# GpSimd issues the first gathers of cached pages ahead of the copy of the finished keys, from eight chunks short of the keys' last chunk on

## The chip, the cores and the metric

The kernel runs as one launch on 8 cores of one Trainium2 chip. Each core takes part of the prompt's rows and up to two of the decode requests. No core waits for another, so the launch is as long as its slowest core. The metric is device microseconds of that core, median of several runs.

## What is computed

One layer of a hybrid decoder: 512 prompt tokens, and 8 requests of 4 new tokens with 2048 cached positions each. Cut to what the change touches:

```python
q, k, v, u, g_attn, g_pool = in_proj(x, ...)             # q and k are normalised by head
k_past = cache_k[l][page_table].reshape(b_s, past_len, N_HEADS, HEAD_DIM)
v_past = cache_v[l][page_table].reshape(b_s, past_len, N_HEADS, HEAD_DIM)
o_attn = stick_breaking(q, concat(k_past, k), concat(v_past, v), sb_bias, pos_s, k_pos_s)
merged = sigmoid(g_attn) * (o_attn @ w_attn_proj) + sigmoid(g_pool) * pool_branch(u)
x = x + merged @ w_out
x = x + (silu(gate) * up) @ w_down                       # SwiGLU of the normalised x
k_new, v_new, pool_new are outputs as well
```

All weights are fp32, 512 KB per chunk. They are streamed once through each core.

## The kernel before, in words

**The weight stream.** `STREAM` (line 84) is a list of 444 chunks, each `KC` = 2 tiles of 128 rows by 512 columns (512 KB). Its head mixes two kinds. Chunks of kind "key/value" make the keys and values of every token that the core's rows may attend to: two blocks of 8 chunks for the keys (the last of them is chunk 82), then two for the values (chunks 88 to 109 and 110 to 119). "Own" chunks make what only the core's own rows need. In the second key block there are 5 own chunks after each key chunk, in the first value block 2, and in the second none. `K_END` = 87 is the last chunk ahead of the values. TensorE takes the chunks in order (`key_value_chunk`, lines 846 to 852 and, for own chunks, 817 and 891), and adds one to the semaphore `used` after each.

**The ring.** SyncE issues one DMA per chunk, in order (`load`, line 769). Each waits until the chunk that last held the same place in SBUF has been used. `ring()` (line 239) plans the places: each has a span of chunks in which weights may lie there, as `(-1, K_END)`. The places "early" (under the buffers of the cached pages and of the scores) and "more" (under further page buffers) hold weights until `K_END` and pages after that. Behind `K_END` the ring is therefore short: on core 7, chunks 60 to 83 are each loaded into the place of the chunk 20 before, chunks from 95 on into the place of the chunk 8 before, until attention sets other buffers free.

**The cached pages.** A cache part is a pair of pages. For each part GpSimd issues two indirect DMAs for keys (`cache_k` into `kc`, `kc_more`, `kc_b`) and two for values (`cache_v` into `vc`, ...), in `gather`, line 1840; one moves 128 rows of 4 KB. Line 993 (`score`) multiplies the queries with a part's keys, line 1054 (`apply_cache`) the weights with its values. `K_PAGES` and `V_PAGES` places are filled at the start; each later gather waits until the part that held the place has been scored or applied. What each core has:

| core | role | requests | gathers at the start |
|---|---|---|---|
| 0 | many | 1 | 8 |
| 1, 6 | few3, few4 | 1 | 8 |
| 2, 4 | few1, few2 | 2 | 12 |
| 3, 5 | few6, few7 | 0 | none |
| 7 | few5 | 1 | 6 |

**GpSimd's queue.** In this order it holds: sums and memsets, a small copy of the state, a wait until the keys are finished (`keys_made`), the copy of the core's own keys to `k_out` (line 1848), the DMA of it to `k_new` (line 1850), a wait for `n_turned` and `k_stored`, the load of `u_ext` (line 1855), a wait for `index_steps` and for `used` to reach `K_END + 1`, the gathers of the start, and then the later gathers and the stores, by tick. A tick is the clock of the plan: one per own chunk, four per value chunk. Scores begin at tick 99 (`AT_FIRST`), which is inside the first value block.

Of the kernel before, what the change touches and what calls it, by code (L numbers as in the profile page):

```python
# [88 lines left out]
KV_LAST = [STREAM.index((KV, i, KV_CHUNKS - 1)) for i in range(KV_BLOCKS)]  # L89

K_END = STREAM.index((KV, 2, 0)) - 1
# [38 lines left out]
QUERIES_AT = [END[KV_LAST[0]] + 10, END[KV_LAST[0]] + 13]  # L130
Q_ROOT, Q_TURN = 2, 4
AT_FIRST = END[KV_LAST[1]] + 17

APPLY_HALF = [END[KV_LAST[2]] + 7, END[KV_LAST[3]] + 6]
APPLY_NEW, TURN_S = END[KV_LAST[3]] + 7, END[KV_LAST[3]] + 9
# [12 lines left out]
IN_PAGES, IN_V = 5, 4  # L148
# [5 lines left out]
class Role:  # L154
# [5 lines left out]
    def __init__(s, name, own, seq, requests, halves, every, held, raw, parts, ahead, ahead_v):  # L160
# [47 lines left out]
        s.AT = {unit: u for u, unit in enumerate(s.AT_ORDER)}  # L208
        s.SCORE_AFTER = [AT_FIRST + int(every * u) for u in range(s.AT_UNITS)]

# [14 lines left out]
        s.UNITS = len(s.UNITS_AT)  # L225
        assert s.UNITS_AT[-1][2] + Q_TURN < min(AT_FIRST, U_TURN_AFTER[0])
        s.ring()
# [11 lines left out]
    def ring(s):  # L239

        always = PLACES

        def x_free(at):
            tiles = [kt for half in range(2) for kt in range(KD)
                     if at < (half * KD + kt + 1) * 4 * s.X_WIDTH and (half * KD + kt) * 4 * s.X_WIDTH < at + 4 * KC * COL]
            return STREAM.index((KV, KV_BLOCKS - 1, max(tiles, default=0) // KC))


        behind = lambda tick: PLACE_OF[tick] + (not s.within(tick))
        scored = lambda kind, part: behind(s.SCORE_AFTER[s.AT[kind, part]])  # L250
        turned = lambda kind, part: behind(s.SCORE_AFTER[s.AT[kind, part]] + TURN_W)
        keys_used = [scored(PROMPT, s.P_UNITS // 2 * 2 - 1 - n) for n in (2, 0)]
        values_used = [behind(tick) for tick in s.APPLY_HALF]
        pages_used = [scored(CACHE, s.CACHES - 1), behind(s.APPLIED_LAST)] if s.REQ else [-1, -1]
        samples_turned = turned(CACHE, s.CACHES - 1) if s.REQ else turned(PROMPT, s.P_UNITS - 1)
        pooled = PLACE_OF[POOLED_AT]
        s.GP_IN_FROM = LAST[B_GATE_POOL]
        s.X_OWN_FROM, s.H_FROM, s.PSC_FROM = min(T_AFTER), LAST[B_OUT], KV_LAST[-1] + (s.REQ > 1) if s.HALVES else behind(s.APPLIED_LAST)
        base = [(-1, always)] * s.RAW
        if s.HALVES and not s.REQ:  # L260
            base = [(-1, always)] * (s.RAW - BASE_LATE) + [(K_END, always)] * BASE_LATE
        if s.HALVES:
            spans = {
                "base": base,

                "early": [(-1, K_END) if s.REQ else (K_END, always)] * (IN_PAGES - 1) + [(-1, K_END)] + [(KV_LAST[0], K_END)] * IN_V + [(-1, s.GP_IN_FROM - 1)],
                "parts": [(KV_LAST[-1], always)] * s.PARTS,

                "x": ([(x_free(j * X_PLACE), (s.X_OWN_FROM if j < 2 else s.H_FROM) - 1) for j in range(4)]
                      + [(-1 if (8 + j) * X_PLACE >= s.X_END else  # L270
                          max(x_free((8 + j) * X_PLACE), pages_used[1], samples_turned) if s.COMPACT else x_free((8 + j) * X_PLACE),
                          always) for j in range(4)]),
                "pages": ([(pages_used[0], always)] * 2 + [(pages_used[1], always)] * 2 if s.REQ else []) + [(turned(PROMPT, s.P_UNITS - 1), always)],

                "pool": [(pooled, LAST[B_ATTN] - 1), (pooled, LAST[B_OUT] - 1), (pooled, always)],
                "soft": [(samples_turned, always)],

                "kT": ([(keys_used[1], min(T_AFTER) - 1), (keys_used[1], LAST[B_OUT] - 1)] if s.COMPACT else
                       [(values_used[1], min(T_AFTER) - 1), (values_used[1], LAST[B_OUT] - 1)] + [(n, always) for n in keys_used]),
                "v": [(values_used[half], always) for half in range(2) for _ in range(2 - s.COMPACT)],  # L280
                "hold": [(n, always) for n in values_used] + [(-1, always)] * 2 if s.COMPACT else [],
                "vs": [(behind(APPLY_NEW), always)],
                "q": [(scored(PROMPT, s.P_UNITS - 1), always), (LAST[B_POOL - 1], always)],

                "spare": [(-1, s.PSC_FROM - 1)] * s.SPARE,
                "more": [(-1, K_END)] * s.PAGE_PLACES,
            }

            pairs = [(-1, always)] * s.PARTS + [(K_END, KV_LAST[2] - 1)]
        else:  # L290
            spans = {
                "base": base,

                "early": [(-1, KV_LAST[-1])] * 2 + [(-1, LAST[B_OUT] - 1)] * 2 + [(-1, PLACE_OF[TURN_S] - 1)] * 2,

                "late": [(LAST[B_POOL - 1], always)] * 3 + [(s.AT_FREE, always)] * 3,
            }
            pairs = [(-1, always)] * s.PARTS
        raws = [span for group in spans.values() for span in group]
        s.GROUP = [name for name, group in spans.items() for _ in group]  # L300
        s.INDEX = [k for group in spans.values() for k in range(len(group))]
        s.SLOTS = len(raws)
        raw_read, pair_read = ([start for start, _ in spans] for spans in (raws, pairs))
        s.SLOT, s.HELD_BY, s.TIMES, times = {}, {}, {}, [0] * s.SLOTS
        s.PAIR, s.PAIR_BEFORE, s.SPLIT = {}, {}, {}
        for n in range(PLACES):
            slot = min((k for k in range(s.SLOTS) if n <= raws[k][1]), key=lambda k: (raw_read[k], k))
            assert raw_read[slot] < n
            s.SLOT[n], s.HELD_BY[n] = slot, raw_read[slot]
            times[slot] += 1  # L310
            s.TIMES[n] = times[slot]
            raw_read[slot] = n
            if s.split(n):
                s.SPLIT[n] = len(s.SPLIT)
                s.PAIR[n] = min((k for k in range(len(pairs)) if n <= pairs[k][1]), key=lambda k: (pair_read[k], k))
                s.PAIR_BEFORE[n] = pair_read[s.PAIR[n]]
                pair_read[s.PAIR[n]] = n

        split_in = lambda n: max(n - (s.AHEAD if n <= K_END else s.AHEAD_V), s.PAIR_BEFORE[n] + 1, 0)
        s.SPLIT_IN = [[n for n in s.SPLIT if split_in(n) == place] for place in range(PLACES)]  # L320
        s.PREPARED_IN = [sorted({*s.SPLIT_IN[n], *range(n + s.AHEAD if n else 0, n + s.AHEAD + 1)}) for n in range(PLACES)]
        after = lambda place: min((n for n in range(PLACES) if s.HELD_BY[n] >= place), default=PLACES)
        s.PSC_AT = after(s.PSC_FROM)
        s.X_OWN_AT = after(s.X_OWN_FROM)
# [291 lines left out]
def build(nc, a, o):  # L616
    with ExitStack() as ctx, nc.psum_tensor("ps", [P, 8, COL], F32) as ps:
# [24 lines left out]
        hi_made, lo_made, used = sem("hi_made"), sem("lo_made"), sem("used")  # L642
# [5 lines left out]
        index_steps = sem("index_steps")  # L648
# [38 lines left out]
        def programs(s):  # L687
            mem = Memory(nc, s, shared)
# [1115 lines left out]
            def gpsimd(pool):  # L1804
# [32 lines left out]
                def gather(cache, index, of_keys, part):  # L1837
                    for j in range(GP):
                        i = part % s.REQ * NPAGE + part // s.REQ * GP + j
                        pool.indirect_dma_start(pages_of(part, of_keys)[:, j, :], None, a[cache],  # L1840
                                                bass.IndirectOffsetOnAxis(index[:, i:i + 1], 0)).then_inc(
                                                    (k_gathered(part) if of_keys else v_gathered(part))[0], 16)

                for q in range(s.REQ):
                    pool.dma_start(o["state_kept"][q * (HIST - NT):(q + 1) * (HIST - NT), :],
                                   a["state"][q * HIST + NT:(q + 1) * HIST, :]).then_inc(stored, 16)
                pool.wait_ge(*keys_made)
                nc.gpsimd.tensor_copy(mem.k_out[:, :, :], mem.kT[:, :, 0:s.ROWS]).then_inc(k_copied, 1)
                pool.wait_ge(k_copied, 1)
# [21 lines left out]
                    values = mem.vs[0:s.NS, :].rearrange("p (i c) -> p i c", i=2) if s.HALVES else mem.v[0:s.NS, :, 0, :]  # L1871
                    pool.dma_start(o["v_new"][s.OWN:s.ROWS, :].rearrange("p (i c) -> p i c", i=2), values).then_inc(stored, 16)

                if s.REQ:
                    pool.wait_ge(index_steps, 7)
                    pool.wait_ge(used, K_END + 1)
                for part in range(s.K_PAGES):
                    gather("cache_k", mem.index_k, True, part)
                for part in range(s.V_PAGES):
                    gather("cache_v", mem.index_v, False, part)  # L1880
                for t in range(AT_FIRST, END[-1] + 1):
                    if t == POOLED_AT:
                        store_u()
                    for u in s.at_step(t, 1):
                        kind, part = s.AT_ORDER[u]
# [3 lines left out]
                    if t - 1 in s.APPLY_CACHE:  # L1889
                        part = s.APPLY_CACHE.index(t - 1)  # L1890
# [162 lines left out]
```

## Time and profile before

| | us |
|---|---|
| median of 3 runs | 826.08 |
| lowest and highest | 823.75 and 829.24 |
| the profiled execution, its own time | 823.44 |
| its span, slowest core (7) | 821.6 |
| spans of cores 0 to 7 | 798.4, 806.9, 818.9, 796.9, 819.5, 818.3, 806.9, 821.6 |

The profiled execution's time is 1.8 us above its span. On core 7 TensorE is busy for 77% of the span, and hardly any other engine half as long; the DMA engines are busy all the time but for a stretch from about 160 to 300 us. The times of the page are from the start of the span. PE is TensorE, DVE VectorE, ACT ScalarE, POOL GpSimd, SP SyncE.

### The profile page before, as it was taken

The page shows a single profiled execution, that of the slowest core. Times are in us where ns is not written, and L with a number is a line of the kernel's source. Part 1 is how long each engine was busy: PE and PEld are TensorE (multiplying, and loading weights), DVE is VectorE, ACT ScalarE, POOL GpSimd, SP SyncE. Part 2 cuts the span into 40 slices and gives each one's busy share as a digit, 9 for nine tenths or more (in the row PEclk, how much of TensorE's full clock was granted, in tenths as well). Part 3 has the DMA queues.
Part 4 walks back from the last instruction along what each step waited for, and adds up shares of the span by engine and source line. Part 5 has one row for each costly group of instructions (what it writes and reads, how often), then busy time and mean ns, then how long its engine had stood idle before and what let it go on. Part 6 is the DMA issues. An engine that isn't in the chain of part 4 may idle for free.

```text
span 821.6 us, 7695 instructions; the slowest of 8 cores (796.9 to 821.6 us)
## 1 busy us (share of the span) xinstructions
PE 636.4 (77%) x3031; PEld 280.2 (34%) x3031; DVE 217.7 (27%) x310; ACT 176.4 (21%) x307; POOL 67.2 (8%) x79
## 2 busy tenths in 40 slices
PE   2789989997788988977976676676776676667676
PEld 2455565656556767522321111111111111111111
DVE  2721761268356664252120101101101010000000
ACT  3511331144345643241120100001100000000000
POOL 3620000003233230000000000000000000000000
PEclk9999999999789999999999999999999999999999
DMA  7999999955859789999999999999999999999996
GB/s 224 310 340 321 341 321 340 326 192 156 299 184 335 244 281 354 338 324 314 345 332 331 333 333 324 342 327 341 322 339 328 328 332 332 330 324 348 327 347 261
DMA packets 70852, 256.19 MB, mean 312 GB/s; under 512 B 8285, under 2 KB 8285, under 8 KB 70672
## 3 DMA queue, kind: packets, MB, share of 16 engines
q1 hardware_dynamic: 65856, 238.05, 87.3%
q0 software_dynamic: 4944, 17.49, 6.4%
q8 instruction: 28, 0.46, 0.2%
q14 instruction: 24, 0.20, 0.1%
HBM read 254.38 MB, written 1.17 MB: 311 GB/s over the span
## 4 chain that ended last, share of the span: by engine, by line
DMA 56%; PE 27%; DVE 8%; ACT 3%; issue 3%; SPq 2%; POOL 0%; DVEq 0%; ACTq 0%; POOLq 0%
DMA few_raw<-weights 48%; PE ps L852 11%; PE ps L891 9%; DMA raw_first<-weights 5%; DMA few_x_own<-x_own 3%; PE ps L817 2%; DVE few_lane L1505 2%; DVE few_w_lo L1435 2%; ACT few_w_hi L1137 1%; DMA few_kc<-cache_k,few_index_k 1%; PE ps L1054 1%; PE ps L993 1%; SPq L1910 1%; SPq L784 1%; SPq L791 1%
## 5 line engine op out<-in xcount | busy, mean ns | idle before, releaser
L891 PE MATMUL ps<-few_raw,few_h_x 128*64 128x512 f32 x580 | 156.3, 622 | 65.6 <-DMA few_raw<-weights 64.8
L852 PE MATMUL ps<-few_xb_hi,few_w_hi 128*128 128x388 f32 x256 | 98.1, 383 | 21.3 <-DVE few_w_lo L1435 21.3
L891 PE MATMUL ps<-few_raw,few_act_x 128*64 128x512 f32 x292 | 78.7, 618 | 34.0 <-DMA few_raw<-weights 33.9
L891 PEld LDWEIGHTS ps<-few_raw,few_h_x 128*64 128x64 f32 x580 | 29.8, 135 | 183.3 <-DMA few_raw<-weights 178.5
L852 PE MATMUL ps<-few_xb_hi,few_w_lo 128*128 128x388 f32 x256 | 90.2, 353 | 0.0
L852 PE MATMUL ps<-few_xb_lo,few_w_hi 128*128 128x388 f32 x256 | 90.1, 352 | 0.0
L852 PEld LDWEIGHTS ps<-few_xb_hi,few_w_hi 128*128 128x128 f32 x256 | 51.0, 199 | 38.5 <-DVE few_w_lo L1435 24.7
L891 PE MATMUL ps<-few_raw,few_xq 128*64 128x512 f32 x232 | 55.3, 601 | 2.6 <-POOL few_xq L1810 1.9
L852 PEld LDWEIGHTS ps<-few_xb_lo,few_w_hi 128*128 128x128 f32 x256 | 51.1, 200 | 1.6
L852 PEld LDWEIGHTS ps<-few_xb_hi,few_w_lo 128*128 128x128 f32 x256 | 50.7, 198 | 0.0
L891 PEld LDWEIGHTS ps<-few_raw,few_act_x 128*64 128x64 f32 x292 | 14.4, 134 | 97.6 <-DMA few_raw<-weights 97.6
L891 PE MATMUL ps<-raw_first,few_h_x 128*64 128x512 f32 x124 | 33.3, 615 | 13.0 <-DMA raw_first<-weights 12.9
L1527 DVE TENSOR_TENSOR few_silu<-ps,few_silu 64x512 f32<-64x512 f32 x15 | 10.2, 682 | 120.4 <-ACT few_silu L1185 120.4
L1527 DVE TENSOR_TENSOR few_hid<-ps,few_hid 64x512 f32<-64x512 f32 x11 | 7.5, 683 | 129.5 <-ACT few_hid L1185 129.5
L1435 DVE TENSOR_TENSOR few_w_lo<-raw_first,few_w_hi 128x1024 fp32r<-128x1024 f32 x22 | 27.7, 1260 | 40.4 <-ACT few_w_hi L1137 40.4
L1435 DVE TENSOR_TENSOR few_w_lo<-few_raw,few_w_hi 128x1024 fp32r<-128x1024 f32 x19 | 24.0, 1265 | 50.0 <-ACT few_w_hi L1137 50.0
L1519 DVE TENSOR_TENSOR few_h<-ps,few_h 64x512 f32<-64x512 f32 x4 | 2.7, 683 | 128.0 <-PE ps L891 128.0
L1185 ACT ACTIVATE few_hid<-ps 64x512 f32<-64x512 f32 x11 | 6.5, 593 | 113.8 <-PE ps L891 113.8
L1185 ACT ACTIVATE few_y<-ps 64x512 f32<-64x512 f32 x4 | 2.4, 594 | 125.9 <-PE ps L891 125.9
L1137 ACT CAST few_w_hi<-few_raw 128x1024 fp32r<-128x1024 f32 x19 | 19.7, 1042 | 45.0 <-DMA few_raw<-weights 39.5
L1137 ACT CAST few_w_hi<-raw_first 128x1024 fp32r<-128x1024 f32 x22 | 22.9, 1043 | 28.5 <-DMA raw_first<-weights 17.9
L891 PE MATMUL ps<-few_raw,few_mix_x 128*64 128x512 f32 x108 | 26.5, 632 | 0.0
(205 smaller groups left out, 617.9 us busy)
## 6 DMA issues: line engine op xcount, KB each, us to landing
few_raw<-weights SPq DMA_DIRECT2D x342, 512.0 KB, 18.7
raw_first<-weights SPq DMA_DIRECT2D x102, 512.0 KB, 18.3
x_raw<-xT SPq DMA_DIRECT2D x6, 388.0 KB, 10.3
x_raw<-xT SPq DMA_DIRECT2D x1, 776.0 KB, 8.1
few_psc<-pool_scale SPq DMA_DIRECT2D x1, 512.0 KB, 9.9
few_x_own<-x_own SPq DMA_DIRECT2D x1, 512.0 KB, 23.9
y<-few_y SPq DMA_DIRECT2D x4, 128.0 KB, 12.4
few_const<-const SPq DMA_DIRECT2D x1, 404.5 KB, 5.2
```

Source lines behind the costliest of these rows:

```text
L784: sp.dma_start(raw(n)[:, :, :].rearrange("p k c -> p (k c)"), a["weights"][n]).then_inc(loaded[s.SLOT[n]], 16)
L791: sp.dma_start(mem.x_raw[:, rest], a["xT"][:, rest]).then_inc(x_in[i], 16)
L817: mm = nc.tensor.matmul(out, x, w[:, k, :], start=start and i == 0, stop=stop and i == 2)
L852: mm = nc.tensor.matmul(ps[:, b, 0:s.TOK], w[:, k, cols], x, start=kt == 0 and part == 0, stop=kt == KD - 1 and part == 2)
L891: mm = nc.tensor.matmul(bank(i)[k * s.ROWS:(k + 1) * s.ROWS, :], operand(i)[:, at, 0:s.ROWS], raw(n)[:, k, :], start=j == 0, stop=kt >= BL ...
L993: mm = nc.tensor.matmul(z[at:at + 32, :], mem.qs[s.request_of(u)][:, p, :], keys, start=p < 4, stop=p >= 4)
L1054: mm = nc.tensor.matmul(S[at:at + 32, :], mem.samples[part % s.REQ][2][:, b * P + at:b * P + at + 32], values[:, :, j * P:(j + 1) * P], st ...
L1137: nc.scalar.copy(hi(n)[:, :, :], raw(n)[:, :, :]).then_inc(hi_made, 1)
L1185: nc.scalar.activation(to, bank(i)[rows, :], ACT.Copy, scale=scale).then_inc(*((low_kept, 1) if s.HALVES else (bank_free[BANK_OF[i]], 1)))
L1435: nc.vector.tensor_tensor(lo(n)[:, :, :], raw(n)[:, :, :], hi(n)[:, :, :].bitcast(F32), ALU.subtract).then_inc(lo_made, 1)
L1505: nc.vector.reciprocal(inv, inv).then_inc(k_normed, 1)
L1527: op = nc.vector.tensor_tensor(to, src, to, ALU.add)
```

## The change

The gathers of the start move up in GpSimd's queue, ahead of the wait for the finished keys, and now wait for `used` to reach `PAGES_FROM + 1` = 80 instead of `K_END + 1` = 88. So that the pages' buffers are free by then, the plan takes the places under them out of the weights' ring after chunk `PAGES_FROM` = 79. On core 7 these are 6 places (4 "early", 2 "more"); worked out by the rule in `ring()`, chunks 82 to 87 then go into the place of the chunk 14 before (19 or 20 without the change), and chunks 92 to 95 into the place of the chunk 11 before (15 to 8 without it); from 96 to 135 nothing differs. On core 2, chunk 94 goes into the place of the chunk 11 before instead of 21, and chunks 88 to 93 of the one 20 before instead of 21.

```diff
+PAGES_FROM = K_END - 8
@@ ring()
-                "early": [(-1, K_END) if s.REQ else (K_END, always)] * (IN_PAGES - 1) + [(-1, K_END)] + ...
+                "early": [(-1, PAGES_FROM) if s.REQ else (K_END, always)] * (IN_PAGES - 1) + [(-1, K_END)] + ...
-                "more": [(-1, K_END)] * s.PAGE_PLACES,
+                "more": [(-1, PAGES_FROM)] * s.PAGE_PLACES,
@@ gpsimd()
+                if s.REQ:
+                    pool.wait_ge(index_steps, 7)
+                    pool.wait_ge(used, PAGES_FROM + 1)
+                for part in range(s.K_PAGES):
+                    gather("cache_k", mem.index_k, True, part)
+                for part in range(s.V_PAGES):
+                    gather("cache_v", mem.index_v, False, part)
+
                 pool.wait_ge(*keys_made)
                 nc.gpsimd.tensor_copy(mem.k_out[:, :, :], mem.kT[:, :, 0:s.ROWS]).then_inc(k_copied, 1)
...
-                if s.REQ:
-                    pool.wait_ge(index_steps, 7)
-                    pool.wait_ge(used, K_END + 1)
-                for part in range(s.K_PAGES):
-                    gather("cache_k", mem.index_k, True, part)
-                for part in range(s.V_PAGES):
-                    gather("cache_v", mem.index_v, False, part)
```

GpSimd's queue on core 7 (role few5), from the end of its memsets on, before:

```order
L1834 MEMSET few5_qblk_1177 128x1024
L1845 DMA state_kept<-state 16x704
L1848 COPY few5_k_out_1198<-few5_kT_1118 128x512
L1850 DMA k_new<-few5_k_out_1198 128x512
L1855 DMA few5_u_ext_1203<-state_turned 128x8x15
L1840 DMA few5_kc_1146<-cache_k,few5_index_k_1171 128x1024 x2
L1840 DMA few5_kc_more_1226<-cache_k,few5_index_k_1171 128x1024 x2
L1840 DMA few5_vc_1147<-cache_v,few5_index_v_1172 128x1024 x2
```

The same place after the change (lines are 1 to 9 higher there):

```order
L1835 MEMSET few5_qblk_1177 128x1024
L1846 DMA state_kept<-state 16x704
L1841 DMA few5_kc_1146<-cache_k,few5_index_k_1171 128x1024 x2
L1841 DMA few5_kc_more_1226<-cache_k,few5_index_k_1171 128x1024 x2
L1841 DMA few5_vc_1147<-cache_v,few5_index_v_1172 128x1024 x2
L1857 COPY few5_k_out_1198<-few5_kT_1118 128x512
L1859 DMA k_new<-few5_k_out_1198 128x512
L1864 DMA few5_u_ext_1203<-state_turned 128x8x15
```

Six gathers stand ahead of the keys' copy now; the copy, its store and the load of `u_ext` stand behind them. On core 2 (role few1, two requests) the same place holds twelve gathers after the change:

```order
L1841 DMA few1_kc_400<-cache_k,few1_index_k_425 128x1024 x2
L1841 DMA few1_kc_b_480<-cache_k,few1_index_k_425 128x1024 x2
L1841 DMA few1_kc_more_487<-cache_k,few1_index_k_425 128x1024 x2
L1841 DMA few1_vc_401<-cache_v,few1_index_v_426 128x1024 x2
L1841 DMA few1_vc_b_481<-cache_v,few1_index_v_426 128x1024 x2
L1841 DMA few1_vc_more_488<-cache_v,few1_index_v_426 128x1024 x2
L1857 COPY few1_k_out_456<-few1_kT_370 128x512
L1859 DMA k_new<-few1_k_out_456 128x512
L1864 DMA few1_u_ext_461<-state_turned 128x8x15 x2
```

No gather was added or dropped; they went up past the keys' copy, its store, the loads of `u_ext` and the waits ahead of these. Cores 3 and 5 hold no pages (`s.REQ` is 0), and neither their queues nor their ring change.

## Rows read from the trace of the kernel before

**Rows 1.** Cores: span in us and mean granted TensorE clock.
```profile
core 2: 818.9 us, clock 0.947
...
core 4: 819.5 us, clock 0.952
core 5: 818.3 us, clock 0.984
...
core 7: 821.6 us, clock 0.972
```

**Rows 2.** Stretches, core 7: busy us of five engines, granted clock, DMA share, GB/s.
```profile
160.00:180.00 20.00, 19.70 (x93) 12.30 (x90) 12.26 (x12) 7.20 (x11) 0.00 (x0) 1.00 0.59 193
180.00:200.00 20.00, 16.27 (x93) 12.64 (x92) 16.12 (x18) 10.05 (x15) 3.06 (x3) 1.00 0.48 168
...
300.00:320.00 20.00, 16.64 (x130) 12.92 (x129) 11.17 (x20) 10.77 (x21) 2.51 (x3) 0.97 1.01 354
...
400.00:700.00 300.00, 215.30 (x848) 45.63 (x846) 27.00 (x41) 30.57 (x53) 0.00 (x0) 0.99 1.00 332
```

**Rows 3.** Chain that ended last, core 7: start us, us, what.
```profile
200.17 2.09 POOL few_kc L1840
...
202.53 8.76 DMA few_kc<-cache_k,few_index_k
```

**Rows 4.** Who waited for whom, TensorE, core 7, 160 to 330 us.
```profile
PE ps L993 <- DMA few_kc<-cache_k,few_index_k: 8.6, 1, 8.6
PE ps L1054 <- DVE few_z_s L1594: 6.1, 3, 2.8
```

**Rows 5.** Stretches, core 7, columns as in rows 2.
```profile
202.80:211.40 8.60, 0.06 (x1) 0.70 0.95 315
211.40:222.00 10.60, 10.58 (x53) 0.76 0.76 255
```

**Rows 6.** Timelines, core 7: start us, us, engine, line, instructions, idle before.
```profile
157.99 4.51 PE L891 MATMUL ps<-few_raw,few_xq 128*64 128x512 f32 x20
192.66 1.53 POOL L1848 COPY few_k_out<-few_kT 128x512 f32<-128x512 f32 x1 [145.84 <-DVE few_kT L1508]
```

**Rows 7.** Groups of GpSimd by line, core 7.
```profile
L1840 POOL DMA_INDIRECT few_vc<-cache_v,few_index_v x16 | 16.8, 1052 | 32.4 <-PE ps L1054 29.4 <-issue 3.0
```

**Rows 8.** DMA issues of core 7, 120 to 145 us: count, KB each, us to landing.
```profile
few_raw<-weights SPq DMA_DIRECT2D x14, 512.0 KB, 17.1
```

**Rows 9.** Stretches, core 2, columns as in rows 2.
```profile
140.00:160.00 20.00, 16.82 (x82) 9.47 (x81) 8.57 (x17) 6.40 (x10) 0.00 (x0) 0.91 1.01 348
160.00:180.00 20.00, 16.20 (x101) 12.27 (x102) 15.34 (x23) 11.12 (x20) 3.79 (x4) 0.80 0.74 257
180.00:200.00 20.00, 9.70 (x62) 5.92 (x61) 7.34 (x16) 5.04 (x13) 15.29 (x15) 0.68 0.90 298
200.00:220.00 20.00, 15.68 (x118) 9.13 (x118) 11.60 (x21) 13.47 (x33) 8.71 (x9) 0.91 1.03 410
```

**Rows 10.** Timeline of TensorE, core 2.
```profile
141.20 4.51 PE L891 MATMUL ps<-few_raw,few_xq 128*64 128x512 f32 x20
148.34 0.63 PE L846 MATMUL ps<-few_xb,few_w_hi 128*128 128x312 f32 x1 [2.63 <-DVE few_w_lo L1435]
```

**Rows 11.** Chain that ended last, core 2.
```profile
128.91 17.05 DMA few_raw<-weights
```

**Rows 12.** Who waited for whom, TensorE, 160 to 330 us: core 2, then core 4.
```profile
PE ps L993 <- DMA few_kc<-cache_k,few_index_k: 10.7, 2, 9.2
PE ps L993 <- DMA few_kc<-cache_k,few_index_k: 10.5, 2, 6.4
```

**Rows 13.** Stretches, core 5, columns as in rows 2.
```profile
160.00:180.00 20.00, 20.00 (x88) 11.43 (x86) 3.13 (x3) 2.69 (x3) 0.00 (x0) 1.00 0.82 311
...
400.00:700.00 300.00, 217.71 (x864) 46.52 (x862) 27.00 (x41) 30.57 (x53) 0.00 (x0) 1.00 1.00 334
```

More of the change, by code:

```diff
@@ L264, in ring @@
                 "base": base,
-                "early": [(-1, K_END) if s.REQ else (K_END, always)] * (IN_PAGES - 1) + [(-1, K_END)] + [(KV_LAST[0], K_END)] * IN_V + [(-1, s.GP_IN_FROM - 1)],
+                "early": [(-1, PAGES_FROM) if s.REQ else (K_END, always)] * (IN_PAGES - 1) + [(-1, K_END)] + [(KV_LAST[0], K_END)] * IN_V + [(-1, s.GP_IN_FROM - 1)],
                 "parts": [(KV_LAST[-1], always)] * s.PARTS,
```

## The prediction, made before the changed kernel was run

> **What bounds the kernel now.** I read the spans of the cores first, because the launch is as long as its slowest core. Four cores end close together: core 7 at 821.6 us, core 4 at 819.5, core 2 at 818.9 and core 5 at 818.3 [rows 1]. Core 5 holds no pages: the change alters neither its queues nor its ring. That is the most important reading here, and it comes before any look at the gathers.
>
> Then the busy time by stretches, to see where time can be won at all. On core 7, from 300 us on, the DMA share is 1.00 and TensorE has idle time: 215.30 of 300 us busy from 400 to 700 [rows 2]. There the weights set the pace, at 332 GB/s, and what remains to be loaded at 300 us fixes the end. Before that there is a hole: the DMA engines are busy for 0.59 of 160 to 180 us and 0.48 of 180 to 200 us, while TensorE is busy for 19.70 of the first 20 us [rows 2]. In this stage the ring is short, so a load is issued only when TensorE has used a chunk. A microsecond by which TensorE gets sooner through this stage lets all later loads start a microsecond sooner, and the end comes as much sooner.
>
> Then the chain, for what holds TensorE there. GpSimd starts the first gather at 200.17 us, and the transfer behind the second one takes 8.76 us [rows 3]. TensorE waits 8.6 us for it, once [rows 4]. The gathers come so late because GpSimd's queue holds the copy of the keys ahead of them, and that copy starts at 192.66 us after 145.84 us of idling [rows 6].
>
> **What the change moves, on core 7.** Chunks 77 to 81 are the 20 matmuls from 157.99 us, 4.51 us long [rows 6]; chunk 79 is the third of five, so `used` reaches 80 at about 157.99 + 3/5 x 4.51 = 160.7 us. Six gathers at 1.05 us each [rows 7], with 0.27 us between two, take 6 x 1.32 = 7.9 us of GpSimd, which did nothing then. So the last is issued by 168.6 us, and with 8.76 us to land [rows 3] all are there by 177.4 us. The first score of a page would start at 202.8 us. The margin is 25 us, so GpSimd's and the DMAs' own times are hidden whatever they come to.
>
> What it takes away: the wait of 8.6 us. What it takes away beside it: the clock. In the wait the granted clock is 0.70, and in the 10.6 us behind it 0.76, with TensorE busy for 10.58 of them; 0.76 means that about half of that stretch runs at 1.2 GHz and the rest at 2.4 [rows 5]. At the full clock the work takes 10.6 x 0.76 = 8.1 us, so 2.5 us more. Together 11.1 us. The ends for the clock are 0 (another wait has put it down by then) and 2.5; I take 2.5.
>
> What it costs: the ring loses 6 places eight chunks sooner, which leaves 14 of 20. A load takes 17.1 us to land [rows 8], and at 332 GB/s one of 512 KB moves in 524/332 = 1.58 us, so some 11 of the 20 are in flight and 9 have landed. With 14 places 5 are still in flight behind these 9, and TensorE waits for none. The gathers add 6 x 1.58 = 9.5 us of DMA time between 160.7 and 180, where 0.41 x 20 = 8.2 us are idle, and 0.52 x 20 = 10.4 us in the 20 us after that [rows 2]. I cost this at nothing; if that cover were gone it is 9.5 us of late weights. The keys' copy is issued as before, since GpSimd is through with the gathers 24 us ahead of it. Sum for core 7: 821.6 - 11.1 = 810.5 us, and at the worst end 821.6 - 11.1 + 9.5 = 820.0 us.
>
> **The same on cores 2 and 4.** Here the waits for pages are 10.7 us and 10.5 us [rows 12]. But the place of landing is a bad one. Core 2 is DMA-bound in the key stage: a transfer that lands at 128.91 + 17.05 = 145.96 us [rows 11] is split and then used at 148.34 us, after TensorE has waited 2.63 us for it [rows 10]. `used` reaches 80 at about 141.20 + 3/5 x 4.51 = 143.9 us [rows 10]. Twelve gathers then join a queue full of weights that TensorE is waiting for. At 348 GB/s [rows 9] a chunk moves in 1.51 us, so the weights behind may be late by anything from 0 (the gathers only fill idle time) to 12 x 1.51 = 18.1 us (the gathers go wholly first). No row shows the two queues in this stage. The nearest is core 2 at 200 to 220 us, with both at work and 410 GB/s in sum [rows 9], which says that neither stood still; I take the middle, 9.0 us. Then core 2 gets 10.7 - 9.0 = 1.7 us, and ends at 817.2 us; core 4 gets 1.5 us and ends at 818.0 us. The idle share of the DMA engines bounds this too: on core 2 it is 0.26 x 20 + 0.10 x 20 = 7.2 us from 160 to 200 us [rows 9], and filling it is what the gain must be paid from.
>
> The Trainium skill has a rule for this (DMA: Bandwidth & Descriptors, "Queues, rings and completion order"): each DMA engine takes turns between the queues that have work, a packet at a time. Worked out from it, as an estimate: each queue gets half of 410 GB/s, a chunk of weights needs 2.56 us, and the sixth chunk behind the one that lands at 145.96 us is 6 x (2.56 - 1.51) = 6.3 us late, by which core 2 would end at 818.9 - 10.7 + 6.3 = 814.5 us. It speaks against the change in its first 20 us, and by this price it loses less than the wait gives.
>
> **The sum.** After the change the slowest core is core 5, at 818.3 us. The launch is 1.8 us above the span of its slowest core (823.44 against 821.6), so 820.1 us against 823.44: 3.3 us less. The median of the runs shown is 826.08 us, 2.6 us above the profiled execution; on that scale the forecast is 826.1 - 3.3 = 822.8 us. Of the 11.1 us that core 7 wins, 7.8 are lost on the fact that it isn't the only late core.
>
> **The rivals.**
> *Weights starved.* On cores 2 and 4 the twelve gathers go first, all 18.1 us of them, while TensorE waits for weights. For it: the wait for weights at 146 us [rows 10, 11]. Against it: the 410 GB/s with both at work. Core 2 would end at 818.9 + 18.1 - 10.7 = 826.3 us and the launch at 828.1, that is 4.7 us slower than before, 830.8 us on the median's scale. It decides from the point where the weights are late by more than 10.7 + (821.6 - 818.9) = 13.4 us.
> *The wait is handed on.* On core 7 the scores of the sample wait for VectorE and ScalarE as well: the longest other wait is 6.1 us, line 1054 behind `few_z_s` [rows 4]. What TensorE wins, these chains may take back, since the wait for pages gave them slack. If 8 of the 11.1 us go this way, or the 9.5 us of DMA time are not covered, core 7 ends between 818.5 and 820.0 us and the launch between 820.3 and 821.8 us; on the median's scale 823 to 824.5. This is hard to tell from the forecast, as core 5 covers it.
> *Core 5 isn't the floor.* The runs without a profile may have core 7 later against core 5 than this one: then as much as the whole 11.1 us counts, 815 us. For it: the median lies 2.6 us above the profiled execution, and nothing says on which core. Against it: core 5's TensorE is busy for all of 160 to 180 us and its DMA share is 1.00 from 400 to 700 us, at 334 GB/s as on core 7 [rows 2, 13], so nothing makes it faster.
> *The change doesn't do what it says.* A gather could wait for something else at 160.7 us. The index is made early (`CONST_AT` = 3), so I hold this for small; the time would be the old one, 826.
>
> **How the numbers follow.** Chances: forecast 0.60, handed on 0.17, weights starved 0.11, core 5 no floor 0.09, nothing happens 0.03. A measurement of this kernel can tell about 1% from no change. 1% faster than 826.1 is 817.8 us: only the case without the floor reaches it, and not in all of it, 0.07. 1% slower is 834.4 us: the starved case has its centre at 830.8 and reaches this only if the late start costs clock as well, 0.06. The rest, 0.87, is within 1%. The range of 8 in 10 goes from 817.5 us, inside the case without a floor, to 829.0 us, short of the starved case's centre.
>
> **What would show it.** Right: core 5 is the slowest or within 2 us of it at 818 us; on core 7 gathers begin near 161 us, line 993 no longer waits for `few_kc`, the DMA share from 160 to 200 us rises from 0.54 to above 0.7, and its span is 9 to 12 us shorter; on cores 2 and 4 waits for split weights between 146 and 165 us grow by 4 to 12 us. Wrong: a span of core 5 that moves by over 2 us, core 2 or 4 above 822 us, or a new wait of 6 us or more on core 7 between 200 and 300 us.

## The result, and the profile after

The changed kernel takes 820.42 us (median of 10 runs) where the kernel before takes 823.97 us (10 runs on the same chip). The ratio is 0.9951, with a 95% interval of 0.9933 to 0.997: faster by half a per cent. The forecast was 0.996 (3.3 us off 826.1). Its profiled execution takes 817.74 us, 1.8 us above the span of its slowest core. In some executions of any of these kernels the cores of one die show a lower granted clock and end later, and the ratios, the medians of the cores' spans and the counts of slowest cores here and below leave these out.

The spans of the cores, with the granted clock, are the first thing to put beside [rows 1]:

```profile
core 0: 807.9 us, clock 0.959
...
core 2: 814.8 us, clock 0.939
...
core 4: 815.0 us, clock 0.951
core 5: 815.9 us, clock 0.989
...
core 7: 810.1 us, clock 0.979
```

Core 7 went from 821.6 to 810.1 us, 11.5 us sooner. Cores 2 and 4 won 4.1 and 4.5 us, and cores 1 and 6, now at 802.3 and 801.6, won 4.6 and 5.3 (both had 806.9). Core 5, which has no pages, is the slowest now; it and core 3, which has none either, both ended 2.4 us sooner, so a span can move by that much without any change to its core's program. And core 0 lost 9.5 us (798.4 to 807.9), which nobody sees in the launch's time as it still ends 8 us ahead of the last.

The same stretch of core 7 as in [rows 2] (busy us of TensorE, its weight loads, VectorE, ScalarE and GpSimd, then granted clock, DMA share, GB/s):

```profile
160.00:180.00 20.00, 19.70 (x94) 12.30 (x91) 12.03 (x12) 7.24 (x11) 6.54 (x6) 1.00 0.98 305
```

From 160 to 180 us the DMA share is 0.98 where it was 0.59, with TensorE as busy as before (19.70 us both times); in the next 20 us it is 0.59 where it was 0.48. The gathers lie in time that was idle. The timeline of GpSimd on core 7, and behind it the first score of a page on TensorE (start us, us, engine, line, what), answer to [rows 6] and [rows 3]:

```profile
161.93 1.03 POOL L1841 DMA_INDIRECT few_kc<-cache_k,few_index_k  x1 [116.84 <-PE ps L892]
...
192.88 1.54 POOL L1857 COPY few_k_out<-few_kT 128x512 f32<-128x512 f32 x1 [23.05 <-DVE few_kT L1509]
...
203.05 1.07 PE L994 MATMUL ps<-few_kc,few_qs 128*32 128x256 f32 x16
```

The first gather starts 38 us sooner than before (200.17), and the copy of the keys starts as it did (192.66). The score started at 211.42 us before and took 1.93 us, so TensorE is 8.4 us ahead there. In the waits of TensorE on core 7, line 994 no longer has an entry for `few_kc`; the longest is this (us in total, times, longest), which had 6.1 us in three waits [rows 4]:

```profile
PE ps L1055 <- DVE few_z_s L1595: 4.9, 2, 2.8
```

The other side shows on the cores whose weights were late already. The chain that ended last on core 0, before and then after (start us, us, what):

```profile
130.68 18.14 DMA many_raw<-weights
```

```profile
127.04 19.14 DMA many_raw<-weights
...
150.46 31.87 DMA many_raw<-weights
```

One load of weights takes 31.87 us after the change; the load ahead of it in the chain took 19.14, that is 12.7 us less. In those 31.87 us the two DMA queues moved this (packets, MB, share of the 16 engines; q1 is SyncE's queue, q0 GpSimd's):

```profile
q1 hardware_dynamic: 1640, 5.96, 60.6%
q0 software_dynamic: 1232, 4.59, 40.4%
```

The 4.59 MB are the eight gathers (8 x 0.524 MB) and the store of the keys (0.39 MB). The gathers alone are 12.7 us at the 330 GB/s that this core moved from 160 to 180 us. They did not go first, for weights moved beside them all the time, but by the time this load landed all of their bytes had gone by. On core 0 the DMA engines had no idle time to give, as the same stretch of before and then of after shows:

```profile
160.00:180.00 20.00, 15.57 (x80) 10.19 (x78) 12.84 (x20) 13.77 (x19) 10.55 (x10) 0.91 1.00 347
```

```profile
160.00:180.00 20.00, 12.93 (x41) 7.45 (x39) 7.35 (x6) 7.24 (x9) 1.53 (x2) 0.81 1.01 330
```

The DMA share is 1.0 both times. TensorE is busy for 12.93 instead of 15.57 us from 160 to 180 us, and its granted clock is 0.81 instead of 0.91.

### The profile page after: what moved, and what is told of

Same layout as the page of the kernel before. It is cut to its first block, busy times and chain, and to the rows that moved or that the text cites. A ratio compares the mean times of both kernels' runs of the same rounds, so it can differ in the third digit from the quotient of the medians.

```text
span 815.9 us, 6937 instructions; the slowest of 8 cores (794.5 to 815.9 us)
## 1 busy us (share of the span) xinstructions
PE 651.6 (80%) x2770; PEld 273.4 (34%) x2770; DVE 215.2 (26%) x242; ACT 168.4 (21%) x247; POOL 37.2 (5%) x42
## 4 chain that ended last, share of the span: by engine, by line
DMA 50%; PE 30%; DVE 10%; ACT 4%; POOL 3%; issue 2%; SPq 1%; DVEq 0%; ACTq 0%; POOLq 0%
DMA few_raw<-weights 40%; PE ps L853 15%; PE ps L892 12%; DMA raw_first<-weights 9%; DVE few_lane L1506 3%; DVE few_w_lo L1436 2%; POOL few_total L1815 2%; DMA x_raw<-xT 1%; PE ps L818 1%; ACT few_w_hi L1138 1%; DVE few_sum_p L1619 1%; DVE few_kT L1509 1%; POOL few_xq L1811 1%; PE ps L1029 0%; ACT few_soft L1270 0%
## 5 line engine op out<-in xcount | busy, mean ns | idle before, releaser
L853 PE MATMUL ps<-few_xb_hi,few_w_hi 128*128 128x512 f32 x256 | 108.6, 424 | 18.0 <-DVE few_w_lo L1436 18.0
L853 PE MATMUL ps<-few_xb_lo,few_w_hi 128*128 128x512 f32 x256 | 102.4, 400 | 0.0
L853 PE MATMUL ps<-few_xb_hi,few_w_lo 128*128 128x512 f32 x256 | 102.3, 400 | 0.0
L853 PEld LDWEIGHTS ps<-few_xb_hi,few_w_hi 128*128 128x128 f32 x256 | 48.9, 191 | 43.4 <-DVE few_w_lo L1436 23.7
L853 PEld LDWEIGHTS ps<-few_xb_lo,few_w_hi 128*128 128x128 f32 x256 | 49.1, 192 | 12.3 <-issue 1.9
L853 PEld LDWEIGHTS ps<-few_xb_hi,few_w_lo 128*128 128x128 f32 x256 | 48.9, 191 | 11.9
L1528 DVE TENSOR_TENSOR few_silu<-ps,few_silu 64x512 f32<-64x512 f32 x15 | 10.2, 682 | 118.8 <-ACT few_silu L1186 118.8
L892 PE MATMUL ps<-few_raw,few_xq 128*64 128x512 f32 x172 | 41.3, 599 | 0.0
L892 PE MATMUL ps<-raw_first,few_xq 128*64 128x512 f32 x148 | 37.0, 615 | 5.1 <-POOL few_xq L1811 5.1
L892 PE MATMUL ps<-raw_first,few_h_x 128*64 128x512 f32 x112 | 30.1, 616 | 11.6 <-DMA raw_first<-weights 11.4
```

The costliest lines, as they stand in the source:

```text
L853: mm = nc.tensor.matmul(ps[:, b, 0:s.TOK], w[:, k, cols], x, start=kt == 0 and part == 0, stop=kt == KD - 1 and part == 2)
L892: mm = nc.tensor.matmul(bank(i)[k * s.ROWS:(k + 1) * s.ROWS, :], operand(i)[:, at, 0:s.ROWS], raw(n)[:, k, :], start=j == 0, stop=kt >= BL ...
L1528: op = nc.vector.tensor_tensor(to, src, to, ALU.add)
```

## The experiments

Each was timed against the kernel before on the chip it ran on. The first four share a chip on which the kernel before took 830.96 us. The next four share another with 826.28 us, and the last two a third with 824.35 us. Since the launch shows only its slowest core, the table gives what each core won or lost against before, in us: the difference of the medians of its span over the runs of both kernels. For cores that an experiment doesn't touch it shows how far such a difference wanders: mostly 2 us, up to 2.9. A gain depends on the chip as well: the cores other than 5 run the changed kernel in e6_floor_lifted and in e4_after_again, and core 4 wins 4.9 us in the one and 9.3 in the other. So rows are best compared within a chip.

| | ratio (95%) | 0 | 1 | 2 | 3 | 4 | 5 | 6 | 7 |
|---|---|---|---|---|---|---|---|---|---|
| e1_order_only | 0.9963 (0.9936 to 0.9991) | -0.4 | -9.7 | -3.6 | -0.8 | -1.6 | -1.1 | -6.9 | -7.5 |
| e2_ring_only | 0.9993 (0.9972 to 1.0014) | -0.7 | -0.5 | +1.1 | -1.5 | 0.0 | +0.6 | -0.5 | -2.0 |
| e3_core7_only | 0.9979 (0.9947 to 1.001) | +0.2 | +2.0 | +1.3 | -0.5 | -0.7 | -2.6 | -0.6 | -5.3 |
| e6_floor_lifted | 0.9937 (0.9912 to 0.9963) | +8.1 | -11.9 | -3.2 | -1.0 | -4.9 | -22.3 | -7.9 | -8.4 |
| e4_after_again | 0.9935 (0.9912 to 0.9957) | +9.0 | -3.4 | -6.0 | -0.2 | -9.3 | -2.0 | -6.3 | -5.3 |
| e5_keys_only | 0.9959 (0.9931 to 0.9987) | +4.3 | -3.0 | -3.3 | 0.0 | -4.9 | -2.1 | -4.4 | -6.6 |
| e7_order_history_late | 0.9942 (0.9918 to 0.9967) | +1.6 | -9.6 | -4.2 | -1.6 | -12.6 | -2.9 | -6.3 | -9.6 |
| e8_history_late | 0.9949 (0.9924 to 0.9974) | +9.1 | -3.7 | -4.7 | -0.5 | -7.9 | -2.0 | -7.9 | -8.8 |
| e9_late_floor_lifted | 0.9916 (0.9884 to 0.9948) | +0.9 | -10.7 | -4.8 | +1.0 | -7.5 | -21.5 | -8.5 | -9.3 |

**e1_order_only: the place in the queue without the head start.**

```diff
-PAGES_FROM = K_END - 8
+PAGES_FROM = K_END
```

> The gathers stand ahead of the keys' copy in GpSimd's queue as in the changed kernel, but wait for all 88 chunks, and the ring of weights is that of before. Theory A (the place in the queue held the gathers up; the eight chunks' head start is not needed and only takes DMA time from late weights): core 7 has a margin of 25 us in the changed kernel, so it still ends near 810 us, with no wait of line 993 for few_kc; core 0, which the early gathers cost 9.5 us (798.4 to 807.9), is back at 797 to 800 us; cores 2 and 4 end at 811 to 815 us; core 5 stays at 816 to 819 us, so the launch is at a ratio of 0.995 to before (0.993 to 0.998). Theory B (the head start matters): core 7 keeps 3 us or more of its wait for few_kc and ends at 814 to 819 us, cores 2 and 4 at 816 us or later.

Core 7 wins 7.5 us and no longer waits for the first page, and core 0 is back where it was (-0.4). In the changed kernel on the same chip (e6_floor_lifted, but for core 5) core 7 wins 8.4 us and core 0 loses 8.1. So the place in the queue is what held the gathers up, and the head start is what core 0 pays for. Theory A missed cores 2 and 4, though: 3.6 and 1.6 us instead of some 4 to 8, where the changed kernel has 3.2 and 4.9 on this chip. GpSimd's timeline on core 4 says why:

```profile
169.61 0.61 POOL L1859 DMA_DIRECT2D k_new<-few_k_out  x1 [0.30 <-POOL few_k_out L1857]
194.85 1.82 POOL L1864 DMA_DIRECT2D few_u_ext<-state_turned  x2 [24.63 <-DMA k_new<-few_k_out]
```

GpSimd issues the store of the keys at 169.61 us, right behind twelve gathers in its own DMA queue, and then stands still for 24.63 us until it has landed. The gathers of later pages are behind this wait, the next of them at 196.98 us. TensorE pays for it (us in total, times, longest):

```profile
PE ps L994 <- DMA few_kc<-cache_k,few_index_k: 5.3, 1, 5.3
```

The moved step was moved past a store whose landing GpSimd waits for. The changed kernel has the same wait, 11.6 us long on core 2 where it was 3.9:

```profile
POOL few_u_ext L1864 <- DMA k_new<-few_k_out: 11.6, 1, 11.6
```

**e2_ring_only: the shorter ring without the earlier gathers.** The two spans in `ring()` as changed, the gathers where they were.

```diff
-"more": [(-1, K_END)] * s.PAGE_PLACES,
+"more": [(-1, PAGES_FROM)] * s.PAGE_PLACES,
... and the same in "early"
```

> The places are taken out of the weights' ring after chunk 79 as in the changed kernel, but the gathers stand and wait as before. Theory (the shorter ring costs nothing, because a queue of landed and flying weights is left): every core within 2 us of before: core 7 at 820 to 823 us, core 2 at 817 to 820, core 0 at 797 to 800; ratio 1.000 (0.998 to 1.003). Rival (the shorter ring is what delays weights on cores 0, 2 and 4): core 2 or 4 is 4 us or more later than before; core 0 has no places to give and stays as before in either case.

The ratio is 0.9993, and no core moves by more than the 2 us that untouched ones do. Eight chunks of a shorter ring cost nothing that can be seen.

**e3_core7_only: the change on one core.**

```diff
+        s.SOONER = name == "few5"
+        s.PAGES_FROM = PAGES_FROM if s.SOONER else K_END
...
+                if s.SOONER:
+                    first_gathers()
                 pool.wait_ge(*keys_made)
```

> Only role few5 (core 7) has the change; all other cores run as before. Theory (the cores are independent, and the launch is the slowest of them): core 7 at 810 us, cores 2 and 4 at 818 to 820 us, core 0 at 797 to 800 us, core 5 at 816 to 819 us; the launch at a ratio of 0.997 (0.995 to 0.999), so most of the gain of the whole change. Rival (the cores share memory bandwidth, so that core 5 gained its 2.4 us from the earlier gathers of others): core 5 falls below 816.5 us only when the others change as well, and core 7 gains less than 9 us by itself.

Core 7 alone goes from a median of 827.3 to 822.0 us. The others with pages stay within 2.0 us. On this chip core 4 is the slowest in 8 of 9 runs, so the launch gains 0.2%, and the interval includes 1. The 5.3 us are less than the expected 11 (and below the 9 us that the rival named), but core 7 also won only 5.3 us in e4_after_again with every core changed, against 8.4, 8.8 and, in the profiled execution, 11.5: its gain scatters from chip to chip and by run, whatever the others do. One thing that can take it back is in the trace of e3_core7_only, a wait for a later value page that the changed kernel's profiled execution does not have:

```profile
PE ps L1057 <- DMA few_vc<-cache_v,few_index_v: 7.9, 2, 4.8
```

The same wait is 2.4 us in the profiled execution of e4_after_again and 6.5 us in that of e8_history_late. So the cores are independent within what this shows; that core 7's neighbours add some 3 us to its gain is not excluded.

**e6_floor_lifted: the changed kernel with less work on core 5.** The values and keys of core 5 leave out the product of the inputs' low parts with the weights' high parts.

```diff
-for part, (w, x) in enumerate(((hi(n), x_hi), (hi(n), x_lo), (lo(n), x_hi))):
+products_of = ((hi(n), x_hi), (lo(n), x_hi)) if s.name == "few7" else (...)
+for part, (w, x) in enumerate(products_of):
```

> The changed kernel, but on core 5 (role few7) the keys and values leave out one of the three products, that of the inputs' low parts with the weights' high parts, so that its TensorE has about 100 us less to do there. Theory (core 5 alone hides what the change wins): core 5 ends 10 us or more earlier, the slowest core is 2 or 4 at 813 to 818 us, and the launch is at a ratio of 0.991 (0.988 to 0.994) to before, against 0.995 with core 5 as it is. Rival (core 5's end is set by its weights alone): core 5 stays within 3 us of 818 us and the ratio at 0.995.

Core 5 ends 22.3 us sooner, and the launch is now as long as core 4 (slowest in 7 of 7 runs): 0.9937. On this chip core 4 stood above core 5 before (828.0 against 823.8), so most of what is won here is core 4's own 4.9 us, and the ratio is no better than that of e4_after_again with core 5 whole (0.9935). The experiment says little of core 5's part. Its better form is e9_late_floor_lifted below.

**e4_after_again: the changed kernel beside the following ones.**

> The changed kernel itself, beside the next ones on one chip. Expected of it: ratio 0.995 (0.992 to 0.998); core 0 some 8 us later than before, cores 1, 6 and 7 8 to 12 us sooner, cores 2 and 4 3 to 5 us sooner, cores 3 and 5 as before.

Core 5 is the slowest in all 6 runs, at a median of 818.3 us (820.3 before on this chip). Core 0 loses 9.0 us, as expected. The other sizes were missed: cores 1, 6 and 7 win 3.4, 6.3 and 5.3 us instead of 8 to 12, cores 2 and 4 6.0 and 9.3 instead of 3 to 5.

**e5_keys_only: half of the gathers ahead of the copy.**

```diff
                 for part in range(s.K_PAGES):
                     gather("cache_k", mem.index_k, True, part)
-                for part in range(s.V_PAGES):
-                    gather("cache_v", mem.index_v, False, part)
...
+                for part in range(s.V_PAGES):
+                    gather("cache_v", mem.index_v, False, part)
                 for t in range(AT_FIRST, END[-1] + 1):
```

> As the changed kernel, but only the gathers of keys stand ahead of the copy; the gathers of values are issued where all were before (after the load of u_ext). Theory (each early gather makes the weights behind it late where the DMA engines have no idle time, and only the key pages are waited for): core 0 loses half as much as in the changed kernel, 3 to 5 us instead of 8; cores 2 and 4 end 1 to 4 us sooner than in the changed kernel; cores 1, 6 and 7, where the gathers fill idle time, stay within 2 us of the changed kernel. Rival (the delay comes from the shorter ring or from GpSimd's queue, not from the gathers' bytes): core 0 still loses 7 us or more. Second rival (the value pages then come too late): line 1055 waits for few_vc by 3 us or more on cores 2 and 4, and they end no sooner than in the changed kernel.

Core 0 loses 4.3 us, half of 9.0 with half of the gathers, and in its chain the load of weights behind them takes 25.51 us where the one ahead of it took 18.49: 7.0 us more, where it was 12.7 with all of them. That is a delay in proportion to the bytes that join late weights. But cores 2 and 4 end later than in the changed kernel, not sooner: the six value gathers now lie ahead of the next key gather in GpSimd's queue, and TensorE waits for that on core 2:

```profile
PE ps L994 <- DMA few_kc<-cache_k,few_index_k: 4.7, 1, 4.7
```

The second rival had the sign right and the page wrong on these two cores: it is a later key page that comes late, not the value pages.

**e6_sixteen: twice the head start.**

```diff
-PAGES_FROM = K_END - 8
+PAGES_FROM = K_END - 16
```

> All gathers of the start 16 chunks short of the keys' last chunk instead of 8. Theory (the gathers only push weights back that TensorE waits for, and the pages were in time already): core 0 loses as much as with 8 chunks or up to 3 us more (8 to 11 us against before), cores 2 and 4 end 0 to 4 us later than in the changed kernel, core 7, whose loads then come into its DMA-bound part, ends 0 to 4 us later than in the changed kernel. Rival (earlier is better on cores 2 and 4, since more of the gathers' time falls beside TensorE's work): they end 2 us or more sooner than in the changed kernel.

The median is 827.22 us against 826.28 before, from 4 runs, too few for a ratio. In the profiled execution core 0 is at 808.4, cores 2 and 4 at 822.1 and 822.8, core 7 at 819.7 us: the whole gain is gone. TensorE's waits for split weights (line 847) on core 2 come to 8.8 us from 130 to 330 us, where the kernel before has 6.1.

It was to cost up to 4 us against the changed kernel on cores 2 and 4, and cost 8 us on core 4 (814.8 in the profile of e4_after_again). On core 2 it was 13.6 us (822.1 against 808.5, which is 5.3 us under the median of that core in e4_after_again), on core 7 9.1 instead of up to 4 (819.7 against 810.6). Core 0 is no later than with eight chunks (808.4 against 809.4). So the head start can be too long. But this edit also takes the places out of the ring 16 chunks ahead, and no run has that alone: whether the gathers' bytes or the shorter ring made cores 2, 4 and 7 late is open.

**e7_order_history_late: the gathers at chunk 88, and no store awaited ahead of later gathers.** As e1_order_only, with

```diff
-                pool.wait_ge(n_turned, s.UNITS)
-                pool.wait_ge(k_stored, 16)
-                for q, at in enumerate(s.U_SAMPLE):
-                    pool.dma_start(mem.u_ext[...], a["state_turned"][...]).then_inc(state_in, 16)
...
                 for t in range(AT_FIRST, END[-1] + 1):
+                    if t == HISTORY_AT:        # AT_FIRST + 20; the four lines above
+                        load_history()
```

> As e1_order_only (gathers ahead of the copy, but after all 88 chunks), with one more edit: the wait for k_stored and the load of u_ext stand at tick 119, behind the first of the later gathers, instead of right behind k_new. In e1_order_only GpSimd stood still for 24.6 us on core 4 between k_new and u_ext, while k_new's bytes lay behind twelve gathers in GpSimd's DMA queue, and line 994 then waited 5.3 us for the gather of a later key page. Theory (that wait is what order-only lost on core 4 and 2): line 994's wait for few_kc on core 4 falls below 2 us, and cores 2 and 4 end 2 to 5 us sooner than in e1_order_only (core 4 at 1 to 5 us under the changed kernel's). Rival (the gathers themselves land too late when they start at chunk 88): line 994 still waits 4 us or more for few_kc.

On core 4 the wait for `few_kc` is down from 5.3 us to this, though `k_new` itself still takes 22.6 us to land:

```profile
PE ps L995 <- DMA few_kc<-cache_k,few_index_k: 0.9, 1, 0.9
```

Core 4 wins 12.6 us instead of 1.6, core 2 4.2 instead of 3.6 (0.6 more where 2 to 5 were expected). The two experiments ran on different chips. Against the changed kernel on the same chip, core 4 was 3.3 us behind in e1_order_only and is 3.3 us ahead here (12.6 to 9.3), so the moved wait is worth some 6.6 us there, and the rest of the 11 goes with the chip. Core 0 loses 1.6 us, which is no more than cores wander. Against the changed kernel it is as good or better on every core but core 2 (4.2 us won instead of 6.0). The launch is not better: 0.9942 against 0.9935, within each other's intervals, because core 5 is the slowest in 5 of 7 runs.

**e8_history_late: the same edit on the changed kernel.**

> The changed kernel (gathers from chunk 79 on, shorter ring) with the wait for k_stored and the load of u_ext moved to tick 119. Theory (with the head start k_new's bytes are through before a later gather is needed, so the wait in GpSimd's queue costs nothing there): every core within 2 us of the changed kernel: 0 at +8 to +10 us against before, 2 and 4 at -4 to -9, 7 at -5 to -11; ratio 0.9935 to 0.996. Rival (the 11 to 12 us in which GpSimd stands still behind k_new cost cores 2 and 4 in the changed kernel too): cores 2 and 4 end 3 us or more sooner than in the changed kernel on the same scale.

Each against before on its own chip, all cores are within 2 us of e4_after_again but core 7, which has -8.8 against -5.3. With the head start, the store is through before a later gather is needed, so the wait that was lengthened costs nothing there: the rival's 3 us on cores 2 and 4 did not come.

**e9_late_floor_lifted: e7 with core 5's work cut as in e6_floor_lifted** (the same product is left out).

> e7_order_history_late with core 5's share of products left out as in e6_floor_lifted (the inputs' low parts with the weights' high parts, role few7 alone). Theory (the spans of single cores tell what the launch is worth without core 5): core 5 ends 15 to 25 us sooner, the slowest core is 2 or 4, 4 to 6 us under the slowest of before, and the ratio is 0.990 (0.986 to 0.993) against 0.994 with core 5 whole. Rival (another limit, such as memory shared by all cores, holds the launch): the ratio stays at 0.994 or above.

Core 5 ends 21.5 us sooner, core 2 is the slowest in 5 of 7 runs and core 4 in 2, and the ratio is 0.9916 (0.9884 to 0.9948). The middle is where the theory put it and below e7's 0.9942, but the intervals overlap. What is clear is the name of the slowest core, and that it stands at 814.9 us (median) where core 5 stood at 817.4 in e7, on another chip. So taking core 5 away lets the launch gain 0.84% instead of 0.58%, and no more, because core 2 is next.

## Why the prediction was right, and where it was not

**The floor: right.** The sum ended with core 5, untouched at 818.3 us, as the slowest core. In the runs of the changed kernel, core 5 is the slowest in 6 of 9, at a median of 817.9 us. The other three are core 2's, whose median is 814.8 but which reaches 819.6. Hence 0.9951 against the forecast 0.996. One sign of being wrong was "a span of core 5 that moves by over 2 us", and in the profiled execution it moved by 2.4 (818.3 to 815.9); the median of 817.9 us did not, so this part rests on the median. The rival in which core 5 is no floor was priced at 815 us as if core 7 alone were left; the prediction's own sums have cores 2 and 4 at 817.2 and 818.0 us, and with core 5's work cut these two do stand in the way.

**Core 7: right in its mechanism, and in its size in the profiled execution.** Six gathers from 161.9 us (forecast: 160.7), issued by 169.8 (168.6). The wait of 8.6 us is gone, and the first score of a page starts at 203.05 us (202.8). The clock from 202.80 to 211.40 us, now full of work, is 1.00; it was 0.70 in the wait and 0.76 behind it [rows 5]:

```profile
202.80:211.40 8.60, 8.52 (x53) 5.88 (x51) 7.58 (x12) 5.39 (x10) 3.20 (x2) 1.00 0.87 244
```

TensorE is 8.4 us ahead at that score, and the later gathers that wait for its scores start 9.2, 10.2 and 11.3 us sooner (204.43, 215.32 and 232.52 us instead of 213.65, 225.54 and 243.82). The sum was 11.1 us; the span went down by 11.5. The medians of four other comparisons give 5.3 to 8.8 us, below the 9 to 12 that were to show it right, so the profiled execution is at the good end. That the shorter ring costs nothing is shown by e2_ring_only.

**Cores 2 and 4: the mechanism right, its size not.** The step that came out otherwise is "I take the middle, 9.0" for how late the weights come. One load in core 2's chain takes 25.52 us where the one in [rows 11] took 17.05, and this is how TensorE meets it (start us, us, what):

```profile
153.05 25.52 DMA few_raw<-weights
...
180.93 0.24 DVE few_z_s L1598
181.21 0.40 PE ps L994 x16
```

VectorE splits the late weights first (1.22 us from 179.68) and comes to `few_z_s` only then, so TensorE's wait has that name (143 to 200 us; 1.7 us before):

```profile
PE ps L994 <- DVE few_z_s L1598: 4.3, 1, 4.3
```

The sample's score at 181.21 us, the last ahead of those of the pages, started at 176.13 us before, 5.1 us sooner. On core 4 it starts at 177.77 us instead of 170.97, 6.8 us later. Two executions never run quite alike: core 2 was 2.6 us ahead of before at the key chunk that it multiplies at 145.72 us (148.34 before), and core 4 was 1.7 us behind at the same chunk (143.77 and 142.10). That was not the gathers' doing, as the first was issued at 144.41 us on core 2 and at 142.41 us on core 4, where the weights of that chunk had landed already. Counted from there the weights cost 7.7 and 5.1 us, not 9.0. Core 2 won 4.1 us instead of 1.7, core 4 4.5 instead of 1.5; medians of the changed kernel on other chips give 3.2 to 6.0 and 4.9 to 9.3 us. The sign for this step, waits for split weights that grow by 4 to 12 us between 146 and 165 us, did not come. They fell from 2.6 to 0.5 us on core 2 and from 1.6 us to none on core 4; the lateness stands under other names and partly later.

The row on the DMA engines' idle time, 7.2 us on core 2 from 160 to 200 us [rows 9], stayed above that core's gain. It is no bound in general: core 4's engines are idle for 0.37 x 20 = 7.4 us from 160 to 180 us in the profile before and for none of the next 20, and in e4_after_again it won 9.3 us.

The trace agrees with the Trainium skill's rule on turns between the queues (DMA: Bandwidth & Descriptors, "Queues, rings and completion order"). From 160 to 180 us on core 2, with work in both, the queues moved (packets, MB, share):

```profile
q1 hardware_dynamic: 1071, 3.89, 52.2%
q0 software_dynamic: 1068, 3.89, 49.7%
```

So the gathers did not go first. By that rule the estimate was 6.3 us of lateness, between the 5.1 and the 7.7, and 814.5 us for core 2, where the profile has 814.8. That second hit is in part luck, for the estimate knows nothing of the 2.6 us that core 2 was ahead.

**Core 0: missed.** The prediction said nothing of it, since it was 23 us ahead of the slowest. It is the clearest case of the rival "weights starved": DMA share 1.0 throughout, one load late by 12.7 us, 9.5 us longer in all. Yet here too the gathers took turns with the weights and did not go first. e5_keys_only halves the loss with half the gathers, and e1 and e7, which let the eight chunks go by first, remove it.

**Behind the moved step: missed.** The prediction cost the keys' store at nothing, because it is issued as before (194.50 and 194.71 us on core 7). It looked at the issue and not at the landing. On core 2 the store landed 11.6 us behind its issue instead of 3.9. It was free in the changed kernel (e8_history_late) and in e1_order_only it cost core 4 some 6.6 us, most of its gain, which e7_order_history_late gives back.

**The handed-on wait: not in the profiled execution.** There line 1055's wait for `few_z_s` on core 7 fell from 6.1 to 4.9 us, and no new one came. In other executions a wait for a value page, `few_vc`, stands there with 2.4 to 7.9 us, as shown under e3_core7_only. The prediction looked for the rival behind `few_z_s` only. What makes that page late in one execution and not in another was not tried.

## What to carry to other kernels

Rank the units that end late before pricing an edit. Here core 7 won 11.5 us and the launch 3.6, because core 5 was out of reach of the change and cores 2 and 4 stood close by; that arithmetic alone gave the launch's time. A transfer is moved for nothing into time in which the DMA engines are idle. Where they are not, it delays the loads of the other queue by up to the time of its own bytes (12.7 us for one load behind eight gathers on core 0, 8.5 us for one beside twelve on core 2), and it pays only if the wait it removes is longer. A late load may show as a wait for something else, when the engine that prepares it also makes that. When a step moves ahead of a store in a queue, ask for the landing of that store, not its issue, and who waits for it.

## What the runs showed of the hardware

- A store of 256 KB from GpSimd's DMA queue landed in 3.8 to 4.3 us with nothing ahead of it, in 4.9 us when issued 25 us after six gathers (core 7), in 11.6 us when 17 us after twelve (core 2), and in 24.7 us when 1.6 us after twelve (core 4, e1_order_only). SyncE's weights were in flight beside it each time.
- With work in both queues, SyncE's weights and GpSimd's gathers moved the same 3.89 MB each from 160 to 180 us on core 2. On core 0 they moved 5.96 and 4.59 MB in the 31.87 us of one load.
- The DMA engines' rate on core 0 over that stretch stayed at 330 to 333 GB/s. On core 2 it was 389 GB/s from 160 to 180 us, and 336 from 150 to 160 us with the same even mix. Why the same mix reaches a higher rate at one time or on one core than another was not tried.
- Core 5, untouched by any of it, came out 2.0 to 2.9 us below before in five experiments and within 1.1 us in two. Whether its neighbours' earlier gathers help it or the medians wander is open.
